# Attention by head pairs: the two heads' score and output products alternate on the halves of the array

### What is the reference?

```python
ATT_GROUPS = ((128, 1), (512, 4), (2048, 16))   # window, dilation
SEQ, HEAD_DIM, BLK = 256, 64, 128
...
def dilated_mixer(x, w_q, w_o, kv_blocks):
    q = jnp.einsum('bsd,dc->bsc', x, w_q).reshape(B, S, N_GROUPS, HEADS_PER_GROUP, HEAD_DIM)
    outs, lses = [], []
    for g, (window, d) in enumerate(ATT_GROUPS):
        k_res, v_res = kv_blocks[g]
        o, lse = dilated_group_attention(q[:, :, g], k_res, v_res, d, window // d)
        outs.append(o)
        lses.append(lse)
    w = jax.nn.softmax(jnp.stack(lses, axis=-1), axis=-1)
    o = jnp.einsum('bshg,bshge->bshe', w, jnp.stack(outs, axis=3))
    o = o.reshape(B, S, ATT_WIDTH).astype(x.dtype)
    return jnp.einsum('bsc,cd->bsd', o, w_o)
```

### What was edited?

A unit on TensorE is now a pair of heads and a query tile, 8 in all. For each group of keys the score products of the two heads follow one another, one on rows 0 to 63 of the array, the other on rows 64 to 127, into PSUM banks 0, 1 and 2, 3. The output products alternate in the same way on the two column halves. TensorE's order in step m is: scores of pair m+1, transposes of head 0 of pair m, outputs of pair m-1, transposes of head 1 of pair m. VectorE takes both maxima of pair m+1, then divides both heads of pair m, then keeps the outputs of pair m-2. ScalarE does both exponentials of pair m+1 and then both copies of pair m. There are four probability buffers instead of two; the two new ones lie in `gb`, which holds the layer norm's scales and shifts, so that their next load waits until the attention is done. The small statistics have four places instead of two.

```diff
--- before.py
+++ after.py
@@ -90,7 +90,7 @@
         flag = sb("flag", [P, 1], I32)
         stats = sb("stats", [P, TT, HALF, 6])
         mv = sb("mv", [P, TT, 4])
-        soft = sb("soft", [P, 2, 4])
+        soft = sb("soft", [P, 4, 4])
         lg = sb("lg", [P, TT, E])
         pr = sb("pr", [P, TT, E])
         prio = sb("prio", [P, E])
@@ -137,7 +137,8 @@
         mask2 = view(2 * NG * SEQ).rearrange("p (b n) -> p b n", b=2)
 
         masked = [mask2[:, 0, :], mask2[:, 1, :], res[:, 0, 0:NG * SEQ], res[:, 1, 0:NG * SEQ]]
-        probT = view(2 * NG * SEQ).rearrange("p (b n) -> p b n", b=2)
+        probT2 = view(2 * NG * SEQ).rearrange("p (b n) -> p b n", b=2)
+        probT = [probT2[:, 0, :], probT2[:, 1, :], gb[:, 0, 0:NG * SEQ], gb[:, 1, 0:NG * SEQ]]
         atth = parts[:, 0, 0:H // 2 * SEQ].rearrange("p (c t) -> p c t", c=H // 2)
         attl = parts[:, 1, 0:H // 2 * SEQ].rearrange("p (c t) -> p c t", c=H // 2)
 
@@ -383,6 +384,8 @@
             for n in range(4):
                 if n:
                     pool.wait_ge(tok_ok, 2 * n)
+                if n == 2:
+                    pool.wait_ge(o_ps, H // 2 * TT)
                 for v, vec in enumerate((ln_g, ln_b)):
                     pool.dma_start(gb[:, v, :], vec[n // 2, n % 2:n % 2 + 1, :].to_broadcast([P, D])).then_inc(gb_in, 16)
                 if n == 3:
@@ -561,60 +564,61 @@
             values(0, NG - 1)
 
 
-            units = [(pair, t, h) for pair in range(H // 2) for t in range(TT) for h in range(2)]
-
-            def scores(n):
-                pair, t, h = units[n]
-                r = slice(HD * h, HD * h + HD)
-                if n >= 2:
-                    pe.wait_ge(max_ok, n - 1)
+            units = [(pair, t) for pair in range(H // 2) for t in range(TT)]
+
+            def scores(m):
+
+                pair, t = units[m]
+                if m >= 1:
+                    pe.wait_ge(max_ok, 2 * m)
                 w = (t + 1) * P
-                o = banks(2 * (n % 2), 2).rearrange("p (g k) -> p g k", k=SEQ)
                 for g in range(NG):
                     c = g * (AW // P) + pair
-                    last = pe.matmul(o[:, g, 0:w], qryT[r, c, t * P:(t + 1) * P], keyT[r, c, 0:w], start=True, stop=True)
+                    for h in range(2):
+                        r = slice(HD * h, HD * h + HD)
+                        o = banks(2 * h, 2)[:, g * SEQ:g * SEQ + w]
+                        last = pe.matmul(o, qryT[r, c, t * P:(t + 1) * P], keyT[r, c, 0:w], start=True, stop=True)
                 last.then_inc(sc_ps, 1)
 
             def turn_probs(n):
-                pair, t, h = units[n]
+                w = units[n // 2][1] + 1
                 pe.wait_ge(prob_ok, n + 1)
                 if n >= 1:
                     pe.wait_ge(pT_ok, n)
-                w = t + 1
-                for g in range(NG):
-                    for k in range(w):
-                        m = g * w + k
-                        last = pe.transpose(banks(4, 2)[:, m * P:(m + 1) * P], masked[n % 4][:, m * P:(m + 1) * P], ident)
+                for m in range(NG * w):
+                    last = pe.transpose(banks(4, 2)[:, m * P:(m + 1) * P], masked[n % 4][:, m * P:(m + 1) * P], ident)
                 last.then_inc(pT_ps, 1)
 
-            def outputs(n):
-                pair, t, h = units[n]
-                pe.wait_ge(pT_ok, n + 1)
-                m = n // 2
-                if h == 0 and m >= 2:
+            def outputs(m):
+
+                pair, t = units[m]
+                pe.wait_ge(pT_ok, 2 * m + 2)
+                if m >= 2:
                     pe.wait_ge(o_ok, m - 1)
                 w = t + 1
                 for g in range(NG):
                     for k in range(w):
                         j = g * w + k
-                        c = g * AW + (2 * pair + h) * HD
-                        last = pe.matmul(ps[HD * h:HD * h + HD, 6 + m % 2, 0:P], val[:, k, c:c + HD],
-                                         probT[:, n % 2, j * P:(j + 1) * P], start=(j == 0), stop=(j == NG * w - 1))
+                        for h in range(2):
+                            c = g * AW + (2 * pair + h) * HD
+                            last = pe.matmul(ps[HD * h:HD * h + HD, 6 + m % 2, 0:P], val[:, k, c:c + HD],
+                                             probT[(2 * m + h) % 4][:, j * P:(j + 1) * P], start=(j == 0),
+                                             stop=(j == NG * w - 1))
                 last.then_inc(o_ps, 1)
 
             pe.wait_ge(kq_ok, NG * 2)
             scores(0)
-            scores(1)
             values(1, NG - 1)
             pe.wait_ge(v_ok, NG + 1)
-            N = len(units)
-            for n in range(N + 3):
-                if 2 <= n < N:
-                    scores(n)
-                if 2 <= n < N + 2:
-                    turn_probs(n - 2)
-                if n >= 3:
-                    outputs(n - 3)
+            N = 2 * len(units)
+            for m in range(len(units)):
+                if m + 1 < len(units):
+                    scores(m + 1)
+                turn_probs(2 * m)
+                if m:
+                    outputs(m - 1)
+                turn_probs(2 * m + 1)
+            outputs(len(units) - 1)
             pe.wait_ge(o_ok, H // 2 * TT)
             pe.wait_ge(max_ok, N)
             last_rows(2, att_o, (0, 1), (atth, attl), True)
@@ -846,20 +850,24 @@
                 w = NG * ((n // 2 % 2) + 1) * P
                 act.wait_ge(max_ok, n + 1)
                 act.activation(masked[n % 4][:, 0:w], masked[n % 4][:, 0:w], ACT.Exp, scale=SCALE,
-                               bias=soft[:, n % 2, 1:2], accum_out=soft[:, n % 2, 2:3]).then_inc(exp_ok, 1)
+                               bias=soft[:, n % 4, 1:2], accum_out=soft[:, n % 4, 2:3]).then_inc(exp_ok, 1)
 
             def copy_probs(n):
                 w = NG * ((n // 2 % 2) + 1) * P
                 act.wait_ge(pT_ps, n + 1)
-                if n >= 2:
-                    act.wait_ge(o_ps, n - 1)
-                act.copy(probT[:, n % 2, 0:w], banks(4, 2)[:, 0:w]).then_inc(pT_ok, 1)
-
-            for n in range(TT * H + 2):
-                if n < TT * H:
-                    exp_unit(n)
-                if n >= 2:
-                    copy_probs(n - 2)
+                if n >= 4:
+                    act.wait_ge(o_ps, n // 2 - 1)
+                act.copy(probT[n % 4][:, 0:w], banks(4, 2)[:, 0:w]).then_inc(pT_ok, 1)
+
+            for n in range(2):
+                exp_unit(n)
+            act.wait_ge(tok_ok, 4)
+            for m in range(TT * H // 2):
+                for h in range(2):
+                    if m + 1 < TT * H // 2:
+                        exp_unit(2 * m + 2 + h)
+                for h in range(2):
+                    copy_probs(2 * m + h)
             round_piece(expert_w, 0)
             normalise(2, expert_w, 1)
             round_piece(expert_w, 2)
@@ -1079,44 +1087,46 @@
             def maximum(n):
                 t = n // 2 % 2
                 w = (t + 1) * P
-                dve.wait_ge(sc_ps, n + 1)
+                dve.wait_ge(sc_ps, n // 2 + 1)
                 if n >= 4:
                     dve.wait_ge(pT_ps, n - 3)
                 src = banks(2 * (n % 2), 2)[:, 0:NG * SEQ].rearrange("p (g k) -> p g k", g=NG)[:, :, 0:w]
                 m = (masks if t else masks[:, :, 1:2, :]).rearrange("p g k s -> p g (k s)") if t else masks[:, :, 1, :]
                 dst = masked[n % 4][:, 0:NG * w].rearrange("p (g k) -> p g k", g=NG)
                 chain.link(dve.tensor_tensor_reduce(out=dst, in0=src, in1=m, scale=1.0, scalar=-3.0e38,
-                                                    op0=ALU.add, op1=ALU.max, accum_out=soft[:, n % 2, 0:1]))
-                dve.tensor_scalar(soft[:, n % 2, 1:2], soft[:, n % 2, 0:1], -SCALE, None, ALU.mult).then_inc(max_ok, 1)
+                                                    op0=ALU.add, op1=ALU.max, accum_out=soft[:, n % 4, 0:1]))
+                dve.tensor_scalar(soft[:, n % 4, 1:2], soft[:, n % 4, 0:1], -SCALE, None, ALU.mult).then_inc(max_ok, 1)
 
             def divide(n):
                 w = NG * ((n // 2 % 2) + 1) * P
                 dve.wait_ge(exp_ok, n + 1)
-                chain.link(dve.reciprocal(soft[:, n % 2, 3:4], soft[:, n % 2, 2:3]))
-                dve.tensor_scalar(masked[n % 4][:, 0:w], masked[n % 4][:, 0:w], soft[:, n % 2, 3:4], None,
+                chain.link(dve.reciprocal(soft[:, n % 4, 3:4], soft[:, n % 4, 2:3]))
+                dve.tensor_scalar(masked[n % 4][:, 0:w], masked[n % 4][:, 0:w], soft[:, n % 4, 3:4], None,
                                   ALU.mult).then_inc(prob_ok, 1)
 
             def keep_outputs(m):
 
-                dve.wait_ge(o_ps, 2 * m + 2)
+                dve.wait_ge(o_ps, m + 1)
                 t = m % TT
                 c = slice(t * P, (t + 1) * P)
                 src = ps[:, 6 + m % 2, 0:P]
                 chain.link(dve.tensor_copy(atth[:, m // TT, c], src))
```

(18 more changed lines are left out.)

### Where does the old version spend its time?

How to read it: one execution, slowest core, us unless ns; L and a number is a source line. 1 busy time by engine, 2 the same in 40 slices (tenths; PEclk the granted TensorE clock), 3 DMA queues, 4 the chain that set the end, 5 groups by cost and what they waited for, 6 DMA issues and landing times.

```text
span 1557.2 us, 20543 instructions
## 1 busy us (share of the span) xinstructions
PE 1495.9 (96%) x7875; PEld 1256.2 (81%) x7880; DVE 1164.0 (75%) x863; ACT 935.6 (60%) x686; POOL 35.4 (2%) x22
## 2 busy tenths in 40 slices
PE   8998999979999899999999999999999999999995
PEld 7977999969976688788878878878878887887883
DVE  4575544564455688888888888888888888888886
ACT  4344333343344477677777767767767777776772
POOL 0002000020000200000000000000000000000000
PEclk9998999999999799999999999999999999999998
DMA  9644565545521399899989979989989998998990
GB/s 318 225 149 146 179 189 188 190 132 169 194 73 55 127 377 365 320 344 367 367 300 384 372 284 372 371 295 368 370 331 343 370 365 308 369 364 307 368 360 29
DMA packets 207101, 432.22 MB, mean 278 GB/s; under 512 B 6796, under 2 KB 54372, under 8 KB 207060
## 3 DMA queue, kind: packets, MB, share of 16 engines
q1 hardware_dynamic: 205764, 427.04, 76.9%
q0 software_dynamic: 1296, 4.62, 0.9%
HBM read 430.58 MB, written 1.05 MB: 277 GB/s over the span
## 4 chain that ended last, share of the span: by engine, by line
PE 92%; DVE 4%; issue 2%; ACT 1%; DMA 0%; SPq 0%; DVEq 0%; ACTq 0%
PE ps L416 28%; PE ps L418 28%; PE ps L417 28%; PE ps L646 2%; PE ps L708 2%; PE ps L666 2%; PE ps L575 1%; PE ps L601 1%; DVE chl L956 1%; PE ps L587 1%; DMA raw<-in_a_w_in_dram 0%; DVE arena L1209 0%; DVE arena L1022 0%; PE ps L630 0%; DVE wl L935 0%
## 5 line engine op out<-in xcount | busy, mean ns | idle before, releaser
L935 DVE TENSOR_TENSOR wl<-raw,wh 128x2048 fp32r<-128x2048 f32 x357 | 815.4, 2291 | 266.3 <-ACT wh L741 264.4
L741 ACT CAST wh<-raw 128x2048 fp32r<-128x2048 f32 x357 | 682.9, 1917 | 369.4 <-PE ps L418 366.7
L416 PE MATMUL ps<-wh,parts 128*128 128x512 f32 x1480 | 585.0, 395 | 4.9 <-DVE parts L1180 1.4
L418 PE MATMUL ps<-wh,parts 128*128 128x512 f32 x1480 | 577.3, 390 | 0.0
L417 PE MATMUL ps<-wl,parts 128*128 128x512 f32 x1480 | 576.4, 389 | 0.0
L416 PEld LDWEIGHTS ps<-wh,parts 128*128 128x128 f32 x1480 | 277.9, 188 | 69.9 <-issue 7.5
L418 PEld LDWEIGHTS ps<-wh,parts 128*128 128x128 f32 x1480 | 277.7, 188 | 59.5
L417 PEld LDWEIGHTS ps<-wl,parts 128*128 128x128 f32 x1480 | 278.2, 188 | 55.2
L416 PE MATMUL ps<-chh,wh 128*128 128x256 f32 x736 | 211.7, 288 | 12.5 <-DVE chl L956 7.6
L417 PE MATMUL ps<-chl,wh 128*128 128x256 f32 x736 | 210.8, 286 | 0.0
L418 PE MATMUL ps<-chh,wl 128*128 128x256 f32 x736 | 210.6, 286 | 0.0
(11 more groups left out here) (137 smaller groups left out, 689.6 us busy)
## 6 DMA issues: line engine op xcount, KB each, us to landing
raw<-in_moe_w_gate_dram SPq DMA_DIRECT2D x104, 1024.0 KB, 7.0
raw<-in_moe_w_up_dram SPq DMA_DIRECT2D x96, 1024.0 KB, 7.3
raw<-in_moe_w_down_dram SPq DMA_DIRECT2D x88, 1024.0 KB, 6.7
arena<-in_moe_w_down_dram SPq DMA_DIRECT2D x24, 1024.0 KB, 6.9
arena<-in_moe_w_up_dram SPq DMA_DIRECT2D x16, 1024.0 KB, 6.8
raw<-in_a_w_in_dram SPq DMA_DIRECT2D x12, 1024.0 KB, 12.0
raw<-in_kv_w_dram SPq DMA_DIRECT2D x12, 1024.0 KB, 5.1
raw<-in_ffn_w_gate_dram SPq DMA_DIRECT2D x11, 1024.0 KB, 5.3
```

Of the source, the lines that this page charges most:

```text
L416: pe.matmul(out, sh, mh, start=start, stop=False)
L418: return pe.matmul(out, sl, mh, start=False, stop=stop)
L741: act.copy(wh[:, phase.split(k), :], phase.raw(k)).then_inc(high_ok, 1)
L935: dve.tensor_tensor(wl[:, s, :], phase.raw(k), wh[:, s, :].bitcast(F32), ALU.subtract).then_inc(low_ok, 1)
```

### What were the times without the change?

| what | value |
|---|---|
| device time, median of 3 runs | 1559.99 us (1559.4 to 1560.07) |
| profiled execution: its own time, and its span | 1559.05 us, 1557.2 us |
| PE, DVE, ACT busy over the span | 96%, 75%, 60% |
| mean granted TensorE clock | 0.983 |
| attention units | 440 to 490 us |
| busy from 458.20 to 470.60 us (12.40 us) | PE 11.77, DVE 6.89, ACT 5.55, granted clock 1.00 |
| busy from 483.00 to 492.00 us (9.00 us) | PE 6.62, DVE 4.73, ACT 6.07, granted clock 1.00 |

### Did it help?

The edit hardly moved the run time (+0.44%).

| | before | after |
|---|---|---|
| device time, median of 6 runs | 1559.37 us (1558.70 to 1560.07) | 1566.41 us (1562.52 to 1570.71) |
| profiled execution: own time, span | 1559.05, 1557.2 us | 1562.52, 1560.6 us |
| mean granted TensorE clock of the profiled execution | 0.983 | 0.980 |
| from the first wide scores after the last value products to the first output-projection product | 440.81 to 490.39 = 49.58 us | 438.86 to 494.01 = 55.15 us |

The ratio is 1.0044, 95% interval 1.0026 to 1.0062: slower by 7 us in the medians. The profiled execution is the fastest of the six. The others have a lower mean granted clock the longer they are: 0.979 at 1563.70 us, 0.976 at 1567.79, 0.974 at 1570.71. The kernel before varied by 1.4 us, this one by 8.2 us.

A forecast was written before the change was run, and what follows sets the result against it. TensorE was taken to set the attention stage's pace, 12.44 us a repeat, four repeats; savings of 4.6 us and new waits nearly cancel, giving 1560 us, and incomplete overlap adds 4 to 5: 1564 us predicted, range 1558 to 1578.

The forecast's parts named there:

- The overlap saves 4.6 us a repeat: Attention stage, TensorE: pairing two heads' score and output products saves 4.6 us in each of four repeats.
- The waits give 5.2 us back: Attention, TensorE's transposes wait for VectorE's division behind both maxima: 2.9 us wide, 2.3 us narrow, 5.2 us together.
- A repeat of about 12.6 us, and 1560 us with full overlap: Attention: waits less some 0.5 us of today's idle eat the saving; a repeat stays near 12.6 us, the kernel 1560 us.
- The halves will hardly overlap fully, which adds 4 to 5 us: Attention, TensorE: a quarter of the 4.6 us left standing in each of four repeats adds 4 to 5 us.
- The price put on no overlap at all: Attention, TensorE: if the halves do not overlap, 18 us more, about 1578 us.
- The clock could fall: TensorE: its pauses could also lower its clock; no size given.
- The tail is about 1 us shorter: Attention stage: the new tail was claimed to be about 1 us shorter.
- The way to no loss: Attention: not slower if overlap is complete, since waits and savings then cancel: 1560 us; chance of same 0.35.

### Why was the prediction right in its outcome, and where its steps missed?

It was forecast that the kernel gets slower, 1564 us in a range of 1558 to 1578; it measured 1566.4 us against 1559.4, ratio 1.0044 (1.0026 to 1.0062).

**The cause of the outcome.** The change saves TensorE time by overlapping the two heads' products, spends about all of it on new waits, and loses 7 us more because TensorE's clock falls at these waits (0.50 from 446 to 452 us and from 463 to 466, 0.57 from 476 to 480). The waits come from the order on VectorE: both maxima of the next pair stand ahead of the division that TensorE's next transposes need. Each link has a number. With TensorE's waits filled by products of zeros, so that the clock stayed at 1.00 and the waits stayed as long, the kernel took 1559.4 us (ratio to before 1.0003, 0.9993 to 1.0012): saving and waits cancel within 2 us, and the clock is the 7 us. With only the orders changed, so that VectorE divides before it takes the next maxima and ScalarE makes head 0's copy before the next exponentials, it took 1543.6 us, 22.8 us less than the change and 15.5 us less than before. With VectorE's order alone it took 1554.2 us; ScalarE's alone was not run.

**The overlap saves 4.6 us a repeat** (two heads, a wide and a narrow query tile; there are four). Right. A wide pair's scores take 1.57 us and its output products 1.53 us, as one head's did (1.56 and 1.52). In the score products 12 instructions took the time of 6, in the output products 24 the time of 12. The tails that the forecast took off are in the trace of before: one head's four products last 1.56, 0.93, 1.52 and 0.87 us, 4.88 together, and from each start to the next one 1.49, 0.86, 1.45 and 0.80, 4.60 together.

**The waits give 5.2 us back.** Right: a wait of 2.9 us behind wide scores and one of 2.3 us behind narrow ones were forecast from the durations of the maximum, reciprocal and division, and TensorE waited 2.91 and 2.30 us. Its program has nothing else between the scores and the transposes, so all that VectorE does between the two counted in full. In the whole stage they are 18.5 us and not four times 5.2, since no scores stand in the last narrow iteration. The maxima that read the scores out of PSUM still take 0.96 us each, as in the earlier trace rows, and now stand on the path.

**A repeat of about 12.6 us, and 1560 us with full overlap.** Right, once the clock is held: 12.77 us and 1559.4 us with the waits filled.

**The halves will hardly overlap fully, which adds 4 to 5 us.** Wrong. This step supplied the whole forecast loss, and nothing of it was there: the overlap was full. That the kernel came out slower, as forecast, and near the forecast number was luck: another loss, 7 us of clock, took the place of this one. The price put on no overlap at all, 18 us more, was not met either. With the waits filled and one head's products issued after the other's, the kernel took 1566.8 us, only 7.4 more than with the heads alternating: 2.5 of the 4.6 us a repeat are had as soon as the two heads' products follow each other directly.

**The clock could fall.** Named, but given no time. This was the term that made the measured loss, 7 us. In the profiled execution of the change the narrow iterations took 7.68, 7.18 and 7.00 us against 5.87 to 5.88 with the waits filled, 4.2 us together, and that was the fastest run. The others, up to 1570.7 us, have lower mean clocks, down to 0.974, and so read as the same loss in other amounts. A weak warning stood in the kernel before: its clock is at 0.50 from 509 to 524 us, behind the attention, after TensorE had been busy 0.56 us of the one from 505 to 506 and 1.95 of the two from 506 to 508, at 1.00. So the clock fell there with far less idle time ahead of it than the forecast waits, though behind other, smaller products. In the change it fell at the wait in three of the stage's eight iterations, all narrow (the transposes at 448.27, 462.75 and 476.82 us take 1.54 each, against 0.87 with the waits filled), and at none of the four waits of 2.9 us behind wide scores (0.55 or 0.56 each).

**The tail is about 1 us shorter.** Wrong, 0.1 us: from the last wide scores to the output projection it was 13.54 us before and is 13.43 us with the waits filled. The last transposes and output products still wait one by one for ScalarE's copies of the probabilities, for 0.66, 0.17 and 0.89 us.

**The way to no loss.** It was said that with complete overlap the time would be 1560 us. That condition came true and the time did not, because of the clock; with the clock held it did.

### What carries over to other kernels?

When products are made faster or grouped, walk the order of work on all engines once more: what the engine that reads the result did before the work that TensorE waited for next became TensorE's pauses of 2.91 and 2.30 us. Swapping a few lines of order on two engines turned a loss of 0.44% into a gain of 0.96% here, with the same arithmetic. Most of that gain did not need the alternation: with the same orders but one head's products after the other's, the kernel was still 0.71% faster than before. And price TensorE's pauses twice, as wait and as slower products behind it (here six transposes in 1.54 us at a granted clock of 0.50, against 0.87 at 1.00); filling a pause with products of zeros tells how much is clock, and can itself be a remedy where the pause stays: here it gave 7.0 us back.

### What did the runs show of the hardware that I had not expected?

- Score products on the two row halves and output products on the two column halves overlapped fully in fp32: 12 instructions of wide scores took 1.57 us, 6 took 1.56; of narrow ones, with 128 columns, 12 took 0.94 and 6 took 0.93; of wide outputs 24 took 1.53 and 12 took 1.52.
- Without alternation, two heads' products that follow each other directly still save 2.5 of the 4.6 us a repeat: wide scores take 2.10 us, not twice the 1.56 of one head, and wide outputs 2.46, not twice 1.52.
- Pauses of 2.91 and 2.30 us, with 3.4 us of products at full clock between them, were what TensorE had done when the clock fell to 0.50 at 462.7 us, in the changed kernel; it fell in all three narrow iterations of that run that hold scores of the next pair. More products between the same pauses (one head after the other) did not prevent it (0.66 from 470 to 475 us); products of zeros in the pauses did (1.00 from 440 to 480 us).
